# The attention product with V turned round: V stationary, two heads on two column tiles

### What is the reference?

```python
h = _rmsnorm(x, mix_norm_gain[layer])
q, k, v, conv_in = jnp.split(h @ w_in[layer], [ATTN_WIDTH, 2 * ATTN_WIDTH, 3 * ATTN_WIDTH], axis=-1)
q, k = _rope(_rmsnorm(q, ...), cos, sin), _rope(_rmsnorm(k, ...), cos, sin)
...
scores = jnp.einsum('bnqrhd,bnkrhd->bnrhqk', qb, kb) * (dh ** -0.5)   # causal, dilated window
lse = jax.nn.logsumexp(scores, axis=-1)
p = jnp.exp(scores - lse[..., None])
o = jnp.einsum('bnrhqk,bnkrhd->bnqrhd', p, vv)                        # the product with V
...
mix = jnp.concatenate([attn, u], axis=-1)                             # u: the convolution channels
x = x + mix @ w_out[layer]
```

### What was edited?

The stationary operand is now V (128 keys by the 64 features of one head) and `pT` moves (128 queries). The output of an even head lands on PSUM partitions 0 to 63, that of an odd head on 64 to 127, and the matmuls of the two heads alternate. Steps alternate between the two heads of a pair, so that two heads stand at the same block of queries. The result needs no transpose; instead the reciprocals of the sums are widened by ScalarE and transposed. Heads have four sets of buffers, and those of heads 1 to 3 are loaded before V is stored for pairs 2 and 3.

```diff
-O_AT = 22
+O_AT = 2 * TB + 2
-TAPS_AT = (1, 0, 1, 0, 1, 1, 1, 1)
+TAPS_AT = (1, 1, 0, 0, 1, 1, 0, 1, 1, 1, 1, 1, 1, 1, 1, 1)
...
+def block_of(n):
+    return BLOCKS[n % (2 * TB) // 2]
...
-                sp.wait_ge(mm_full, at(l, MM, U_OUT))
+                sp.wait_ge(upper_free, l + 1)
+                load_head(1, 1)
                 sp.wait_ge(v_stored[0], at(l, 16, 16))
                 load_v(0, 0)
+                load_head(2, 2)
+                sp.wait_ge(qk_stored, at(l, QK_STORES, QK_STORES + 16))
+                load_head(3, 3)
                 store_v(2)
                 store_v(3)
-                load_head(1, 1)
                 sp.wait_ge(v_stored[1], at(l, 16, 16))
                 load_v(1, 1)
...
-                unit(1, 1, U_V + 3, U_V + 3)
+                unit(1, 1, U_V + 3, U_V + 3, upper=True)
...
-                def attend(n):
-                    h, qb = n // TB, BLOCKS[n % TB]
-                    b, hh = h // 2 % 2, h % 2
...
-                    out = stat_s[:, hh * BANK + qb * HEAD_DIM:hh * BANK + (qb + 1) * HEAD_DIM]
                     for kb in range(qb + 1):
-                        last = pe.matmul(out, pT[n % 2][:, kb, :], vp[b][:, kb, hh * HEAD_DIM:(hh + 1) * HEAD_DIM],
-                                         start=kb == 0, stop=kb == qb)
+                        for hh in range(2):
+                            rows = slice(hh * HEAD_DIM, (hh + 1) * HEAD_DIM)
+                            last = pe.matmul(stat_s[rows, qb * P:(qb + 1) * P], vp[b][:, kb, rows],
+                                             pT(2 * s + hh)[:, kb, :], start=kb == 0, stop=kb == qb)
...
-                    if 3 <= n < STEPS + 3:
-                        attend(n - 3)
+                    if n % 2 == 0 and 4 <= n < STEPS + 4:
+                        attend((n - 4) // 2)
...
+                def widen_sums(pair):
+                    act.wait_ge(z_ready, at(l, PAIRS, pair + 1))
+                    act.wait_ge(o_split, at(l, 2 * PAIRS, 2 * pair))
+                    act.activation(z_wide, row_rec[:].rearrange("p h b -> p b h").unsqueeze(3).broadcast_to(
+                        [P, TB, 2, HEAD_DIM]), ACT.Copy).then_inc(z_widened, 1)
...
+                def invert_sums(pair):
+                    dve.wait_ge(exp_done, at(l, STEPS, (pair + 1) * 2 * TB))
+                    dve.reciprocal(row_rec[:], row_sum[pair % 2][:]).then_inc(z_ready, 1)
+
+                def normalize(pair, half):
...
+                    dve.wait_ge(step_done, at(l, STEPS // 2, pair * TB + 7 + half))
+                    cols = slice(half * BANK, (half + 1) * BANK)
+                    dve.tensor_tensor(rinv[:, cols], rinv[:, cols], stat_s[:, cols], ALU.mult).then_inc(o_read, 1)
+
+                def out_lo(pair, half):
...
```

More of the change, by code:

```diff
@@ L88 @@
 TAPS_OWN, TAPS_NEXT, TAPS_LATE, TAPS_ATTN = range(1, 9), range(9, 18), range(18, 20), range(20, TAPS)
-TAPS_AT = (1, 0, 1, 0, 1, 1, 1, 1)
-assert HEADS * sum(TAPS_AT) >= CT * len(TAPS_ATTN)
+TAPS_AT = (1, 1, 0, 0, 1, 1, 0, 1, 1, 1, 1, 1, 1, 1, 1, 1)
+assert PAIRS * sum(TAPS_AT) >= CT * len(TAPS_ATTN)
+def block_of(n):
+    return BLOCKS[n % (2 * TB) // 2]
 def turn_schedule():
     fills = []
-    for n in range(STEPS + 9):
+    for n in range(STEPS + 6):
         if 2 <= n < STEPS + 2:
-            qb = BLOCKS[(n - 2) % TB]
-            for a in range(0, qb + 1, 4):
-                fills.append((n, "p", n - 2, a, min(a + 4, qb + 1)))
+            blocks = block_of(n - 2) + 1
+            for a in range(0, blocks, 4):
+                fills.append((n, "p", n - 2, a, min(a + 4, blocks)))
         for half in range(2):
-            first = n - O_AT - 2 * half
+            first = n - O_AT - half
             if first >= 0 and first % (2 * TB) == 0:
-                fills.append((n, "o", first // (2 * TB), half, None))
+                fills.append((n, "z", first // (2 * TB), half, None))
     return fills
@@ L154, in trunk @@
         small = sb("small", [P, TB * HPT])
-        row_sum = small[:, 0:2 * TB].rearrange("p (h b) -> p h b", h=2)
-        row_rec = small[:, 2 * TB:3 * TB]
+        row_sum = [sb(f"row_sum{i}", [P, 2, TB]) for i in range(2)]
+        row_rec = sb("row_rec", [P, 2, TB])
         neg_max = small[:, 3 * TB:3 * TB + 4]
@@ L178, in trunk, with pT @@
         attn = ExitStack()
[L180 to L183, removed]
+        q_last, k_hh_last, k_ll_last = (sb(n, [P, SEQ], F32R, to=attn) for n in ("q_last", "k_hh_last", "k_ll_last"))
+        q_st = [q_first[:], x_hi[:, PAIRS, :], x_hi[:, PAIRS + 3, :], q_last[:]]
+        k_hh = [k_hh_first[:], x_hi[:, PAIRS + 1, :], x_lo[:, PAIRS + 2, :], k_hh_last[:]]
+        k_ll = [k_ll_first[:], x_hi[:, PAIRS + 2, :], x_lo[:, PAIRS + 3, :], k_ll_last[:]]
         sc = [sb(f"sc{i}", [P, SEQ], to=attn) for i in range(3)]
-        pT = [sb(f"pT{i}", [P, TB, P], to=attn) for i in range(2)]
+        pT_large = [sb(f"pT_large{i}", [P, TB, P], to=attn) for i in range(2)]
+        pT_small = sb("pT_small", [P, 2, 4, P], to=attn)
+        def pT(n):
+            return pT_large[n % 2][:] if block_of(n) >= 4 else pT_small[:, n % 2]
         vp = [x_lo[:, PAIRS + i, :].bitcast(F32).rearrange("p (b c) -> p b c", b=TB) for i in range(2)]
@@ L205, in trunk @@
         stat_b, stat_s = aux
-        o_nat = rinv[:].rearrange("p (b c) -> p b c", b=TB)
+        z_wide = rinv[:].rearrange("p (b h c) -> p b h c", b=TB, h=2)
         qk_scratch = nc.dram_tensor("qk_scratch", (2 * HEADS, 2, 2, HALF, SEQ), F32, kind="Internal").ap()
@@ L244, in trunk @@
         ln_scaled = sem("ln_scaled"); ln_act = sem("ln_act"); ln_hi = sem("ln_hi"); mix_conv = sem("mix_conv")
-        head_loaded = [sem(f"head_loaded{i}") for i in range(2)]
+        head_loaded = [sem(f"head_loaded{i}") for i in range(4)]
         v_loaded = [sem(f"v_loaded{i}") for i in range(2)]
@@ L251, in trunk @@
         o_read = sem("o_read")
+        upper_free = sem("upper_free")
+        z_ready = sem("z_ready"); z_widened = sem("z_widened")
         o_hi = sem("o_hi"); o_split = sem("o_split")
@@ L359, in _ @@
                 load(1, 23)
[L360 to L367, removed]
+                for pair in range(2, PAIRS):
+                    for h in (2 * pair, 2 * pair + 1):
+                        sp.wait_ge(mm_full, at(l, MM, M_SCORE + (pair - 1) * 2 * TB - 1 + h % 2))
+                        load_head(h % 4, h)
+                    sp.wait_ge(step_done, at(l, STEPS // 2, (pair - 1) * TB))
+                    load_v(pair % 2, pair)
                 with sp.Fori(0, (UNITS - 24) // 2) as n:
@@ L393, in _, with unit @@
             for l in range(DEPTH):
-                def unit(slot, buf, ubase, mbase, ustep=0, mstep=0, i=0, norm=None, midway=None):
+                def unit(slot, buf, ubase, mbase, ustep=0, mstep=0, i=0, norm=None, midway=None, upper=False):
                     pe.wait_ge(weights_split, at(l, UNITS, ubase + 3, ustep, i))
                     pe.wait_ge(mm_read, at(l, MM, mbase + 1, mstep, i))
-                    for k in range(KT):
+                    for n in range(KT):
+                        k = (n + KT // 2) % KT if upper else n
                         cols = slice(k * P, (k + 1) * P)
@@ L402, in unit @@
                             pe.wait_ge(x_split, at(l, 2 * KT, norm * KT + k + 1))
-                        if midway and k == KT // 2:
+                        if midway and n == KT // 2:
                             midway()
                         last = split_product(mm[buf], (w_hi[slot][:, cols], w_lo[slot][:, cols]),
-                                             (x_hi[:, k, :], x_lo[:, k, :]), k == 0, k == KT - 1)
+                                             (x_hi[:, k, :], x_lo[:, k, :]), n == 0, n == KT - 1)
+                        if upper and n == KT // 2 - 1:
+                            last.then_inc(upper_free, 1)
                     last.then_inc(mm_full, 1)
@@ L510, in scores @@
                 def scores(n):
-                    h, qb = n // TB, BLOCKS[n % TB]
-                    b = h % 2
-                    if n % TB == 0:
-                        pe.wait_ge(head_loaded[b], at(l, 80 * HEADS // 2, 80 * (h // 2 + 1)))
+                    h, qb = n // (2 * TB) * 2 + n % 2, block_of(n)
+                    b = h % 4
+                    if n % (2 * TB) < 2:
+                        pe.wait_ge(head_loaded[b], at(l, 80 * HEADS // 4, 80 * (h // 4 + 1)))
                     pe.wait_ge(mm_read, at(l, MM, M_SCORE + n + 1))
@@ L536, in turn @@
                     else:
-                        pe.wait_ge(o_read, at(l, HEADS, 2 * which + 4))
-                        blocks = [o_nat[:, qb, :] for qb in range(a * 4, a * 4 + 4)]
+                        pe.wait_ge(z_widened, at(l, PAIRS, which + 1))
+                        blocks = [rinv[:, qb * P:(qb + 1) * P] for qb in range(a * 4, a * 4 + 4)]
                     for c, block_ in enumerate(blocks):
@@ L542, in turn, with attend @@
                     last.then_inc(pt_full, 1)
```

(81 more changed lines are left out.)

### What does the profiler show before the change?

One profiled execution on the slowest core, in us unless ns is written; L12 is line 12 of the kernel. 1 busy time (PEld: TensorE's weight loads), 2 busy tenths in 40 slices (PEclk: granted clock), 3 DMA queues, 4 the chain that ended last, 5 costly groups with the idle time before them and its releaser, 6 DMA issues.

```text
span 2513.8 us, 31236 instructions
## 1 busy us (share of the span) xinstructions
PE 2438.7 (97%) x11696; PEld 2027.0 (81%) x11696; DVE 1591.8 (63%) x1506; ACT 794.2 (32%) x1050; POOL 142.7 (6%) x59
## 2 busy tenths in 40 slices
PE   6999899999999999999999998999999999999998
PEld 4878798878888888888778887987888888888887
DVE  5699886455555555555548998855565555555555
ACT  4232466343222222222232225654322222222221
POOL 1112000110000000000011210011000000000000
PEclk8999999999999999999999999999999999999999
DMA  3132631111111111111102236401111111111111
GB/s 130 37 109 79 190 104 40 42 42 51 51 42 50 50 45 47 50 50 42 46 30 76 83 100 176 110 18 42 51 42 51 50 50 50 42 50 50 44 48 75
DMA packets 46380, 159.35 MB, mean 63 GB/s; under 512 B 7392, under 2 KB 7776, under 8 KB 46304
## 3 DMA queue, kind: packets, MB, share of 16 engines
q1 hardware_dynamic: 44576, 153.27, 20.3%
q10 hardware_dynamic: 1728, 5.05, 0.6%
HBM read 133.12 MB, written 25.17 MB: 63 GB/s over the span
## 4 chain that ended last, share of the span: by engine, by line
PE 76%; DVE 14%; DVEq 5%; issue 2%; ACT 2%; DMA 0%; SPq 0%; ACTq 0%
PE mm L390 47%; PE aux L390 19%; DVE y L1016 7%; PE aux L557 4%; PE mm L521 3%; PE aux L541 2%; DVEq L1018 2%; DVE x_lo L972 1%; DVE w_lo L960 1%; PE aux L414 1%; DVE sc L1144 1%; DVE y L1177 1%; DVEq L1053 1%; DVEq L967 0%; DVEq L1062 0%
## 5 line engine op out<-in xcount | busy, mean ns | idle before, releaser
L390 PE MATMUL mm<-x_hi,w_hi 128*128 128x512 f32 x2304 | 723.3, 395 | 35.0 <-DVE x_lo L972 18.9
L390 PE MATMUL mm<-x_hi,w_lo 128*128 128x512 f32 x2304 | 716.4, 392 | 0.0
L390 PE MATMUL mm<-x_lo,w_hi 128*128 128x512 f32 x2304 | 715.9, 392 | 0.0
L390 PEld LDWEIGHTS mm<-x_hi,w_hi 128*128 128x128 f32 x2304 | 433.1, 189 | 131.1 <-issue 33.1
L390 PEld LDWEIGHTS mm<-x_lo,w_hi 128*128 128x128 f32 x2304 | 435.7, 189 | 95.1
L390 PEld LDWEIGHTS mm<-x_hi,w_lo 128*128 128x128 f32 x2304 | 435.3, 189 | 93.2
L667 ACT ACTIVATE w_hi<-w_raw 128x1024 fp32r<-128x1024 f32 x188 | 197.3, 1059 | 785.6 <-PE mm L390 585.9
L966 DVE TENSOR_TENSOR x<-x,aux 128x1024 f32<-128x1024 f32 x176 | 214.7, 1220 | 126.4 <-PE aux L390 116.8
L960 DVE TENSOR_TENSOR w_lo<-w_raw,w_hi 128x1024 fp32r<-128x1024 f32 x188 | 228.2, 1222 | 53.2 <-ACT w_hi L667 41.6
L1016 DVE SCALAR_TENSOR_TENSOR y<-u_pad,cpar,y (+1 forms) x152 | 210.5, 1385 | 22.3 <-issue 18.8
L978 DVE TENSOR_TENSOR uv<-mm,rinv 128x1024 f32<-128x1024 f32 x44 | 53.9, 1226 | 227.8 <-PE mm L390 227.6
(11 more groups left out here) (157 smaller groups left out, 2373.4 us busy)
## 6 DMA issues: line engine op xcount, KB each, us to landing
w_raw<-weights SPq DMA_DIRECT2D x188, 512.0 KB, 3.5
qk_scratch<-m SPq DMA_DIRECT2D x64, 128.0 KB, 2.1
qk_scratch<-o SPq DMA_DIRECT2D x64, 128.0 KB, 2.1
x_hi<-qk_scratch SPq DMA_DIRECT2D x32, 256.0 KB, 5.7
x<-xT ACTq DMA_DIRECT2D x8, 512.0 KB, 10.7
q_first<-qk_scratch SPq DMA_DIRECT2D x8, 512.0 KB, 3.6
k_hh_first<-qk_scratch SPq DMA_DIRECT2D x16, 256.0 KB, 5.7
k_ll_first<-qk_scratch SPq DMA_DIRECT2D x16, 256.0 KB, 6.2
```

The costliest lines, as they stand in the source:

```text
L390: last = pe.matmul(acc[:, cols], a, b[:, cols], start=start and n == 0, stop=stop and n == 2)
```

### How long did it take before?

| | before |
|---|---|
| time, median of 3 runs | 2514.95 us (2513.8 to 2516.51) |
| the profiled execution | 2515.58 us, its span 2513.8 us |
| TensorE busy | 2438.7 us (97%) |
| TensorE weight loads | 2027.0 us (81%) |
| VectorE busy | 1591.8 us (63%) |
| ScalarE busy | 794.2 us (32%) |
| granted TensorE clock, mean | 0.988 |
| L557, product with V | x1152, 144.8 us busy |
| L541, transposes of the exponentials, second layer | x288, 44.4 us busy |
| chain that ended last | PE 76%, DVE 14%, DVEq 5% |

### What happened to the run time?

Slower: a run takes 1.4% more time than it did.

The changed kernel takes 2550.3 us (2548.32 to 2551.86), the kernel before 2515.73 us in the same comparison: ratio 1.0139, 95% interval 1.0123 to 1.0155, so 35 us slower. The forecast was 2501 us.

The account below looks back on a forecast made before the run. The prediction took TensorE to bound the attention stage, with VectorE next at about 126 us. Per layer, -14 (stage), -3 (tail) and +10 (start) gave -7 us, in two layers -14, so 2501 us, between 2481 and 2524.

Parts of the forecast that it names:

- The product with V: Attention stage: 576 records per layer, about 69 us; turned round with two column tiles side by side, 33 us are left.
- TensorE's need: Attention stage: TensorE, busy 138.2 of 140 us, would need about 36 us less, not all of it time.
- The start: Start of attention stage: store of V for pair 2 behind 4.5 MB of loads; first transpose 10 us later.
- The middle: Attention stage: VectorE's 110 us plus issue before 64 masks make about 126, so at most 14 us gained per layer.
- The tail: End of attention stage: the transposes behind the last division and the wait for it go, about 3 us less.
- The sum: Both attention stages: -14 - 3 + 10 = -7 us per layer, -14 in two layers, giving 2501 us.
- The stated way to a slower kernel: Attention stage: tiles do not overlap, product saves 4 us per layer, tail 3, start costs 13: 2527 us; slower chance 0.25.

### Why the forecast of 14 us less became 35 us more

The main cause of the slowdown is the place of the stores of V in the DMA queue. The change puts the loads of heads 1, 2 and 3 (1.5 MB each) in front of the store of V for the third pair of heads, and the program lets the first transpose of the attention stage start only when that store has landed, since the transposed exponentials are later copied over the tile that it reads. In the second layer the store was issued 7.4 us after its V was ready, and not at once, and landed 20.6 us after its issue instead of 6.7. The first transpose came 18.0 and 21.3 us behind the first mask of the stage (first and second layer) instead of 1.0. With the stores of V for the last two pairs, and one load of V, moved back ahead of the loads of heads 2 and 3, and nothing else changed, the kernel took 2523.95 instead of 2550.3 us.

Two steps of the forecast failed. The saving in the middle was put at 14 us per layer and was 2.7, and the delay of the start was put at 10 us and was 18.7. Below, the middle of the stage is the time from its first transpose to the end of the last product with V.

Point by point:

- **The product with V: right.** The forecast said that two column tiles side by side would bring 69 us per layer down to 33. In busy time of its own records it went from 72.3 to 38.5 us, and one record in a run from 0.119 to 0.055 us. With the two heads of a pair one after the other, and no longer in alternation, a record took 0.099 us and the kernel 2568.89 us, so the overlap is real. The Trainium skill, "TensorEngine Tiling (Array Packing)", Performance Considerations, names this very turn for a moving side of 64 or fewer: "swap + 2× column tiling". The trace agrees, with a factor of 0.099 / 0.055 = 1.8.
- **TensorE's need: too large a saving.** The forecast took 36 us per layer off TensorE. The time in which it was busy at all in the middle fell by 18.4 us in the second layer, from 140.0 to 121.6, though the product's records lost 33.8. Even with 40 of the 44 taps of the convolution left out it was busy 120 us and the middle took 127 to 128. What fills the difference was not isolated.
- **The start: the mechanism right, the term mis-sized.** The forecast named the store behind 4.5 MB of loads and said that the first transpose would come 10 us later. It came 17.0 and 20.3 us later. The forecast divided 4.5 MB by 292 GB/s, got 15, and took off a third without a row for it. The DMA engines, full all the while, moved 273 GB/s in the wait of the first layer and 245 in that of the second, by which 4.5 MB are an estimated 16.5 and 18.4 us. Besides, the second step now needs head 1, for which TensorE waited 8.5 us in the second layer, and the sum had no term for it. In the changed kernel that wait ended 16 us before the store had landed and cost nothing of its own; with the stores moved it is a part of the 4.3 and 5.3 us that are left.
- **The middle: this step failed.** The forecast said "VectorE has 110 us of work in the stage, and some 0.25 us of issue before each of 64 masks makes it about 126: the stage gives 14 us at most per layer", and booked all 14. It gave 2.9 and 2.5. The average hid the distribution: the change puts 13 of the 44 taps in each of the first three pairs of heads and 5 in the last. In the second and third pair VectorE was busy 31.7 us, with gaps 35.9, of 36.8, so the pair took a little more than the 36.6 and 35.2 of before; in the last it was busy 17.9 of 30.2. With 11 taps in every pair, and the stores moved, a stage's middle took 134.6 and 134.9 us and the kernel 2509.66 us. That is 8.3 us less than before, still not 14, and why the rest did not come was not isolated. With 40 of the 44 taps left out the middle took 127 to 128 us, while the same omission in the kernel before took only 2 us from its middle: there TensorE was the bound, in the changed kernel the taps on VectorE are.
- **The tail: right in kind, too large.** Said 3 us, measured 1.7. The division and the last halves of the result's split into a high and a low part still follow the last product, and the reciprocals are transposed behind it too.
- **The sum.** Forecast -14 - 3 + 10 = -7 us per layer; measured -2.7 - 1.7 + 18.7 = +14.2, so 28.5 us in the stages of both layers out of 32.7 in the span. The stated way to a slower kernel, tiles that do not overlap, had the wrong reason: the tiles overlapped, and its 2527 us was too low even so.

What stays open: the kernel with the stores moved has about the same length of both stages as the one before (299.3 against 300.4 us), and yet takes 0.31% more. In the profile the difference stands outside the stages, where the dips of the granted clock fall differently in each execution (its mean over an execution was 0.983 to 0.987, as against 0.984 to 0.989 before). The stretch between the two stages took 1089.5 us before, 1090.9 in the changed kernel and 1093.4 with the stores moved, but also 1093.2 in the kernel before without the taps, so a longer one is not peculiar to the new order; whether the order makes it more frequent was not tried. With the load of head 1 left out as well the time was 2514.13 us, and in seven of ten executions the mean clock was 0.988 to 0.990, which none of the ten with that load reached. Only a part of that gain is seen in the stages.

### What carries over to other kernels?

When a change adds loads to a queue, list what stands behind them and who waits for each of those: a store whose landing frees a buffer belongs ahead of loads that are needed only in the next pair of heads, some 35 us later. When the bound engine gets faster, the next bound must be computed for each stretch of the schedule, not from the stage's average: 44 filler operations in portions of 13, 13, 13 and 5 ate a saving which portions of 11 let through in part.

### What did the runs show of the hardware?

- The order of the instructions decided here how far column tiles overlapped. In alternation a float32 record with 128 moving columns and 64 stationary ones took 0.055 us, with all matmuls of one tile first 0.099 us.
- Where the instructions go over between the full array and column tiles, less of them overlaps. In the kernel before, without taps, the product starts 0.21 us before the recorded end of the transposes in the first pair of lines (0.16 us as the median of its two attention stages), and the scores behind a product 0.19 us before the product's recorded end (timeline):

```profile
293.48 0.63 PE L541 MATMUL aux<-ident,sc 128*128 128x128 f32 x2
293.90 2.02 PE L557 MATMUL aux<-x_lo,pT 128*128 128x64 f32 x16
...
357.09 1.00 PE L557 MATMUL aux<-x_lo,pT 128*128 128x64 f32 x8
357.90 0.36 PE L521 MATMUL mm<-k_hh_first,q_first 128*128 128x256 f32 x1
```

  In the changed kernel without taps they start 0.07 us before it, and the product itself starts 0.06 us before the recorded end of the transposes:

```profile
344.34 0.38 PE L559 MATMUL aux<-ident,sc 128*128 128x128 f32 x2
344.66 1.97 PE L577 MATMUL aux<-pT_large,x_lo 128*64 128x128 f32 x32
346.56 0.50 PE L539 MATMUL mm<-k_hh_last,q_last 128*128 128x512 f32 x1
```

  About 0.1 us at each of 16 passages is an estimated 1.6 us or a little more for a pair of heads, a part of the difference between the 30 us that TensorE was busy there and the 26 that the saving alone would leave. The Trainium skill, "TensorEngine Tiling (Array Packing)", Key Properties, says that a change of the tiling mode drains the engine; the lost overlap agrees with it, though the shapes of the two products differ too and the recorded ends are modelled. What makes up the rest was not isolated.
- While TensorE stood almost idle at the start of the second stage, its granted clock went to 0.57 (1535 to 1540 us) and 0.50, the 1.2 GHz level (1540 to 1560). With the work back at 1559.8 us it was 0.70 from 1560 to 1565 and 1.00, the 2.4 GHz level, from 1565 to 1570.
